# One decoder layer on one core: the second half of each expert's w_down split moves from VectorE to GpSimd

## The chip, the cores and the metric

The kernel runs on one core of one Trainium2 chip. The metric is the device time of one execution in microseconds (us); smaller is better. Of the engines, PE is TensorE, DVE is VectorE, ACT is ScalarE, POOL is GpSimd and SP is SyncE; SP, ACT and POOL also issue DMAs.

## What is computed

The reference is one step of a one-layer decoder on 1024 prompt rows and 32 sample rows: a mixer (Mamba-2 SSD heads and gated-MLP heads), a mixture of 16 experts, and a per-layer embedding. What the change touches is the mixture:

```python
for e in range(N_EXPERTS):
    hid = jax.nn.silu(t @ w_gate[e]) * (t @ w_up[e])
    y = y + comb[:, e:e + 1] * (hid @ w_down[e])
```

`comb` is zero but for two experts per row, so the kernel sorts the 1056 rows by expert and multiplies each row with its two experts alone. Everything is fp32. Matrix products are made of three products of rounded parts: a weight W is split into hi (W rounded to the type fp32r) and lo = W - hi, an activation likewise, and hi·hi + hi·lo + lo·hi is summed.

## The kernel before, in words

The program is written out by hand, one stream of instructions per engine, with semaphores between them. Its stages are the mixer in nine tiles of rows (to about 650 us), the routing (to 672 us), the experts (684 to 1138 us) and the closing stage (embedding, gate, final norm).

In the expert stage the rows stand in **blocks** of 128; every expert has one or more blocks, and `each_block` (L295) runs, on each engine, `one_block` for all blocks of expert e, with `splits` true for an expert's last block and `more` true for all experts but the last. In that last block, ACT and DVE make ready the weights of expert e + 1. Weights come in three pieces: `raw_gu[0]` and `raw_gu[1]` (halves of w_gate and w_up, 8 chunks each) and `raw_d` (w_down, 4 chunks of 128x1024). There is one buffer for each, and one for hi and lo (`w_hi`, `w_lo`, of which `d_hi` and `d_lo` are the w_down part).

- ACT makes the hi part of each chunk (L1471 for gate and up, L1476 for w_down) and counts `w_high` up; DVE follows with lo (L1187 and, through the helper `lo` of L1177, w_down) and counts `w_split` up. The chunks go in the order A0, A1, B, D0, D1 (4, 4, 8, 2 and 2 chunks). On ACT, A0 stands at the front of the block; A1 and B stand behind `b_xT` and `b_hidT(1)`; D0 and D1 come after the block's product with w_down is done (`down_done`), with the eviction of that product (`yb`, L1514) ahead of D0 and the `silu` of the next block's first half between D0 and D1.
- PE, in a block: gate and up for the two halves of the hidden units (96 products, L716 to L718), with the transposes of the first half's hidden rows; then `b_rows` (L726), which waits for the semaphore `gathered`, transposes the **next** block's input rows `xg` (8 transposes, L463) and counts `xTp_done` up; then the second half's hidden transposes, a wait until lo of w_down is there, and 24 products with w_down.
- POOL, in `gather` (L1715): waits for `xTp_done` (the buffer `xg` is free), copies a column of row numbers (L1720) and issues an indirect DMA (L1722) that gathers the 128 rows of the next block into `xg`. It does this once per block and nothing else in this stage.
- ACT's `b_xT` (L1479) and DVE's `b_xT` (L1194) take the transposed rows from PSUM, behind `xTp_done`.
- SP loads `raw_gu[0]`, `raw_gu[1]` and `raw_d` of the expert after next, each as soon as `w_split` tells that its buffer has been read.

So the gather for block k + 2 is issued when PE has transposed the rows of block k + 1, in the middle of block k, and it is needed one block later, in the middle of block k + 1.

Of the kernel before, what the change touches and what calls it, by code (L numbers as in the profile page):

```python
# [24 lines left out]
P = 128  # L25
# [27 lines left out]
def build(nc, i, o):  # L53
# [36 lines left out]
    with ExitStack() as ctx:  # L90
# [93 lines left out]
        STEPS = 2 * KC + DC  # L184
        SPLITS = {"A0": range(KC // 2), "A1": range(KC // 2, KC), "B": range(KC, 2 * KC), "D0": range(2 * KC, 2 * KC + DC // 2),
# [109 lines left out]
        def each_block(eng, one_block):  # L295

            eng.wait_ge(s("plan_ready"), 1)
# [17 lines left out]
        def _(sp):  # L317
# [79 lines left out]
            sp.wait_ge(s("plan_ready"), 1)  # L397
# [7 lines left out]
            with sp.Fori(1, NE) as e:  # L405
                done = sp.snap(STEPS * e)
                gate_up(e, 0, sp.snap(done - KC - DC))
                gate_up(e, 1, sp.snap(done - DC))
                down(e, done)

            for q in range(2):
                sp.wait_ge(s("w_split"), STEPS * NE - DC - (1 - q) * KC)
# [3 lines left out]
            sp.wait_ge(s("w_split"), STEPS * NE)  # L416
# [36 lines left out]
        def _(pe):  # L453
# [13 lines left out]
            pe.wait_ge(s("ident_ready"), 1)  # L467
            pe.wait_ge(s("rows_loaded"), 16 * 7)
            nc.tensor.transpose(bank[0][:, 0:NROWS], rowsT, ident[0:NROWS, 0:NROWS]).then_inc(s("cols_done"), 1)
# [5 lines left out]
            last.then_inc(s("conv_old_done"), 1)  # L475
            pe.wait_ge(s("ws_loaded"), 16)
            wn = cat.rearrange("p (h t) -> p h t", h=GMH)
            for hh in range(GMH):
                last = nc.tensor.transpose(bank[2 + hh // 4][:, (hh % 4) * P:(hh % 4 + 1) * P], wn[:, hh, :], ident[:, :])
                if hh % 4 == 3:  # L480
                    last.then_inc(s("wsT_done"), 1)
# [42 lines left out]
            def tile(t, n, p):  # L524
# [5 lines left out]
                if first:  # L530
                    pe.wait_ge(s("w_x_loaded"), 16)
                    pe.wait_ge(s("cols_ready"), 1)
                    pe.wait_ge(s("conv_old_ready"), 1)
                else:
                    pe.wait_ge(s("decay_ready"), p)
# [62 lines left out]
                if sample:  # L598
                    pe.wait_ge(s("ws_s_ready"), 1)
# [4 lines left out]
                if sample:  # L604

                    pe.wait_ge(s("states_loaded"), 16 * XC)
                    pe.wait_ge(s("xw_ready"), n)
                    for b in range(NSEQ):
                        if b >= 2:
                            pe.wait_ge(s("s_tr_ready"), b - 1)  # L610
                        for c in range(XC):
                            last = nc.tensor.transpose(bank[5 + 2 * (b % 2)][:, c * P:(c + 1) * P], s_nat[:, c, b, :], ident[:, :])
                        last.then_inc(s("s_trp_done"), 1)
                    pe.wait_ge(s("s_tr_ready"), NSEQ)
                    pe.wait_ge(s("ctm_ready"), 1)
# [42 lines left out]
            pe.wait_ge(s("wsT_ready"), 2)  # L658
            z_product(0, 1)
            tile(0, 1, 0)  # L660
            pe.wait_ge(s("w_r_ready"), 1)
# [6 lines left out]
            pe.wait_ge(s("bmm_ready"), 1)  # L668
# [21 lines left out]
            last.then_inc(s("finalp_done"), 1)  # L690


            pe.wait_ge(s("onehot_ready"), 1)
            for t in range(TILES):
                last = nc.tensor.matmul(bank[1][:, 0:NE], R["ones"], R["hot12"][:, t * NE:(t + 1) * NE], start=(t == 0), stop=(t == TILES - 1))
            last.then_inc(s("counts_done"), 1)
# [5 lines left out]
            last.then_inc(s("ranks_done"), 1)  # L702
            pe.wait_ge(s("final_ready"), 1)
            for c in range(2 * TILES):
                if c % TILES == 0:
                    pe.wait_ge(s("hot_ready"), c // TILES + 1)
# [3 lines left out]
            last.then_inc(s("tokens_done"), 1)  # L710
# [21 lines left out]
            def one_block(b, e, splits, more):  # L732
                n = pe.snap(b + 1)
                pe.wait_ge(s("xT_ready"), n)
                steps = STEPS * e if isinstance(e, int) else pe.snap(STEPS * e)
# [12 lines left out]
                pe.wait_ge(s("w_split"), steps + STEPS)  # L748
# [16 lines left out]
            SPLIT_PG = STEPS * NE + 2 * KC  # L765
            SPLIT_ALL = SPLIT_PG + PC

# [35 lines left out]
            pe.wait_ge(s("w_split"), SPLIT_ALL)  # L803
# [24 lines left out]
        def _(dve):  # L828
# [4 lines left out]
            dve.wait_ge(s("cols_done"), 1)  # L833
            V.tensor_copy(cols[:, :], bank[0][:, 0:NROWS]).then_inc(s("cols_ready"), 1)
            dve.wait_ge(s("conv_old_done"), 1)
            V.tensor_copy(conv_old.rearrange("p c q -> p (c q)"), bank[1][:, 0:CC * NSEQ * (TAPS - 1)]).then_inc(s("conv_old_ready"), 1)
            dve.wait_ge(s("incl_ready"), 1)
            for half in range(2):
                dve.wait_ge(s("wsT_done"), half + 1)
                V.tensor_tensor(wsT[:, 4 * half:4 * half + 4, :], bank[2 + half].rearrange("p (h t) -> p h t", h=4),  # L840
                                incl[:, :].unsqueeze(1).to_broadcast([P, 4, P]), ALU.mult).then_inc(s("wsT_ready"), 1)
# [37 lines left out]
            def tile(t, n, p):  # L879
# [108 lines left out]
                if sample:  # L988
                    for g in range(GROUPS):
                        ins = V.tensor_tensor(ctm[:, g, :, :], xcT[:, XC + GROUPS + g, 0:S].unsqueeze(1).to_broadcast([P, NSEQ, S]),  # L990
                                              seq_rows[:, :, :], ALU.mult)
                        if g == GROUPS - 1:
                            own.wait()
                            ins.then_inc(s("ctm_ready"), 1)
# [3 lines left out]
                    for g in range(GROUPS):  # L998
                        ins = V.tensor_tensor(bmm[:, g, :, :], bt[0:S, g * N:(g + 1) * N].unsqueeze(1).to_broadcast([S, NSEQ, N]),
                                              bc(seq_cols[:, :], S, NSEQ, N), ALU.mult)  # L1000
                        if g == GROUPS - 1:
                            ins.then_inc(s("bmm_ready"), 1)
# [45 lines left out]
            V.tensor_tensor(w_r, w_r, bc(cols[:, c_ffn:c_ffn + KC], P, KC, NG + NE), ALU.mult).then_inc(s("w_r_ready"), 1)  # L1048
# [55 lines left out]
            dve.wait_ge(s("iota_ready"), 1)  # L1104
# [18 lines left out]
            V.tensor_tensor(R["hot12"], R["hot"][:, 0:TILES * NE], R["hot"][:, TILES * NE:], ALU.add).then_inc(s("onehot_ready"), 1)  # L1123
# [3 lines left out]
            dve.wait_ge(s("counts_done"), 1)  # L1127
# [10 lines left out]
            V.tensor_copy(plan_u[:, NE:2 * NE], R["cnt"]).then_inc(s("plan_ready"), 1)  # L1138

            dve.wait_ge(s("ranks_done"), 1)  # L1140
# [18 lines left out]
            for q in range(2):  # L1159
                V.tensor_tensor(hs[:, q * TILES:(q + 1) * TILES], bc(R["mod"][:, q * TILES:(q + 1) * TILES], P, TILES, P),  # L1160
                                R["iota"].unsqueeze(1).to_broadcast([P, TILES, P]), ALU.is_equal).then_inc(s("hot_ready"), 1)
# [7 lines left out]
            dve.wait_ge(s("tokens_done"), 1)  # L1169
            V.tensor_copy(token_u[:, 0:BLOCKS], bank[2][:, 0:BLOCKS]).then_inc(s("tokens_ready"), 1)  # L1170
            dve.wait_ge(s("tokens_ready"), 1)
# [7 lines left out]
            def split(e, at):  # L1179
# [3 lines left out]
                for q in steps:  # L1183
# [8 lines left out]
                    ins.then_inc(s("w_split"), 1)  # L1192
# [24 lines left out]
            def one_block(b, e, splits, more):  # L1217
# [31 lines left out]
            for part in ("B", "D0", "D1"):  # L1249
                split(0, part)  # L1250
# [88 lines left out]
        def _(act):  # L1339
# [112 lines left out]
            act.wait_ge(s("finalp_done"), 1)  # L1452
# [130 lines left out]
            act.wait_ge(s("w_split"), STEPS * NE + 2 * KC + PC)  # L1583
# [31 lines left out]
        def _(pool):  # L1615
# [11 lines left out]
                            channel_multiplier=1).then_inc(s("ident_ready"), 1)  # L1627
# [3 lines left out]
                            channel_multiplier=1).then_inc(s("incl_ready"), 1)  # L1631
# [39 lines left out]
            for b in range(NSEQ):  # L1671
# [10 lines left out]
            pool.wait_ge(s("incl_ready"), 1)  # L1682
# [6 lines left out]
                            channel_multiplier=0).then_inc(s("seq_ready"), 1)  # L1689

            tile(0, 1, 0)
            with pool.Fori(1, NT - 1) as t:
# [19 lines left out]
                            channel_multiplier=-1).then_inc(s("iota_ready"), 1)  # L1712


            def gather(b, rows_used, before):  # L1715
# [3 lines left out]
                pool.wait_ge(s("tokens_ready"), 1)  # L1719
# [96 lines left out]
```

## Time and profile before

| what | value |
|---|---|
| runs shown | 1328.31, 1332.95, 1333.29 us; median 1332.95 |
| profiled execution, first to last instruction (its span) | 1329.0 us; no other time of this execution is listed |
| PE busy | 1211.2 us (91%) |
| DVE busy | 701.7 us (53%) |
| ACT busy | 505.0 us (38%) |
| POOL busy | 213.2 us (16%) |

In the expert stage PE is busy nearly all the time at the full clock. A busy share is an average over stages, so for this change only the rows between 672 and 1138 us say something. "Idle before" in a row is the time for which the engine stood still just ahead of the instruction, with the one who ended it.

### The profile page before, as it was taken

What the parts mean: (1) busy time and instruction counts of PE and PEld (TensorE: products, weight loads), DVE (VectorE), ACT (ScalarE), POOL (GpSimd) and SP (SyncE); (2) the same over time, 40 slices, a digit from 0 to 9 for tenths busy, and PEclk for the clock granted to TensorE, in tenths of its full rate; (3) what the DMA queues carried; (4) which work ended last, traced back from release to release, by engine and by line L of the source; (5) the groups of instructions that cost most, each with busy time, mean ns of one, the idle gap of its engine ahead of it and who ended that gap; (6) DMA issues with size and microseconds to landing.
All of it is one profiled execution on the core that took longest, in us unless ns stands there. A gap on an engine that the chain in (4) does not pass through costs nothing.

```text
span 1329.0 us, 17507 instructions
## 1 busy us (share of the span) xinstructions
PE 1211.2 (91%) x6065; PEld 860.7 (65%) x6066; DVE 701.7 (53%) x1343; ACT 505.0 (38%) x860; POOL 213.2 (16%) x336
## 2 busy tenths in 40 slices
PE   2999999999999999989659999999999999599886
PEld 1454555565655554435259899988989999477663
DVE  1344343434343434333665986599966662545454
ACT  0222222213131313121325875588855551433332
POOL 3320202020202020010100000000000000254452
PEclk9999999999999999998669999999999999799998
DMA  9700000000000000024394995599996564223320
GB/s 317 288 1 1 16 0 16 0 16 0 16 0 16 0 17 0 19 73 151 122 289 169 374 369 209 215 373 369 376 368 219 203 212 159 68 68 103 103 76 36
DMA packets 122092, 180.28 MB, mean 136 GB/s; under 512 B 7795, under 2 KB 96479, under 8 KB 122066
## 3 DMA queue, kind: packets, MB, share of 16 engines
q1 hardware_dynamic: 108078, 144.60, 31.9%
q0 software_dynamic: 6512, 21.77, 4.8%
q10 hardware_dynamic: 7476, 13.57, 2.7%
q8 instruction: 15, 0.25, 0.1%
q14 instruction: 11, 0.09, 0.0%
HBM read 151.96 MB, written 27.96 MB: 135 GB/s over the span
## 4 chain that ended last, share of the span: by engine, by line
PE 71%; DMA 7%; DVE 7%; ACT 5%; POOL 5%; issue 3%; ACTq 2%; SPq 0%; POOLq 0%; DVEq 0%
PE bank L457 36%; PE bank L716 10%; PE bank L718 9%; PE bank L717 9%; PE bank L463 4%; DMA raw_gu<-in_w_up 3%; DMA rows<-y_rows,index_u 3%; PE bank L629 1%; DVE w_lo L1187 1%; POOL work_c L1747 1%; POOL small L1636 1%; POOL small L1634 1%; ACT w_hi L1471 1%; DVE work L982 1%; ACT L1415 1%
## 5 line engine op out<-in xcount | busy, mean ns | idle before, releaser
L457 PE MATMUL bank<-weights,work 128*128 128x512 f32 (+3 forms) x1152 | 456.0, 553 | 1.9 <-DVE work L851 1.5
L457 PEld LDWEIGHTS bank<-weights,work 128*128 128x128 f32 (+1 forms) x1152 | 196.2, 182 | 242.4 <-issue 241.7
L716 PE MATMUL bank<-w_hi,xh 128*128 128x256 f32 x768 | 220.3, 287 | 2.7 <-DVE xl L1177 2.7
L718 PE MATMUL bank<-w_hi,xl 128*128 128x256 f32 x768 | 218.2, 284 | 0.0
L717 PE MATMUL bank<-w_lo,xh 128*128 128x256 f32 x768 | 218.2, 284 | 0.0
L1187 DVE SCALAR_TENSOR_TENSOR w_lo<-raw_gu,cols,w_hi 128x512 fp32r<-128x512 f32 x272 | 183.2, 746 | 8.9 <-ACT w_hi L1471 8.2
L1471 ACT ACTIVATE w_hi<-raw_gu,cols 128x512 fp32r<-128x512 f32 x272 | 170.5, 714 | 32.4 <-PE bank L718 19.0
L716 PEld LDWEIGHTS bank<-w_hi,xh 128*128 128x128 f32 x768 | 147.9, 193 | 4.2 <-issue 3.1
L717 PEld LDWEIGHTS bank<-w_lo,xh 128*128 128x128 f32 x768 | 148.1, 193 | 0.8
L718 PEld LDWEIGHTS bank<-w_hi,xl 128*128 128x128 f32 x768 | 147.9, 193 | 0.0
L1634 POOL TENSOR_TENSOR small<-small,norm_c 128x1 f32<-128x1 f32 (+1 forms) x54 | 24.2, 448 | 531.9 <-ACT work L1411 297.2
L716 PE MATMUL bank<-w_hi,hid_hi 128*128 128x512 f32 x192 | 78.5, 409 | 0.0
L1177 DVE TENSOR_TENSOR w_lo<-raw_d,w_hi 128x1024 fp32r<-128x1024 f32 x66 | 77.5, 1216 | 0.1
L885 DVE COPY work<-bank 128x512 f32<-128x512 f32 (+1 forms) x9 | 6.2, 690 | 132.8 <-PE bank L457 132.8
L717 PE MATMUL bank<-w_lo,hid_hi 128*128 128x512 f32 x192 | 75.0, 391 | 0.0
L718 PE MATMUL bank<-w_hi,hid_lo 128*128 128x512 f32 x192 | 75.0, 390 | 0.0
L1720 POOL COPY index_u<-token_u 128x1 uint32 (+1 forms) x25 | 4.9, 198 | 427.6 <-PE bank L463 405.8
L851 DVE TENSOR_TENSOR work<-bank,cols 128x512 f32<-128x512 f32 (+1 forms) x27 | 16.5, 640 | 99.1 <-PE bank L463 99.1
L1476 ACT ACTIVATE w_hi<-raw_d 128x1024 fp32r<-128x1024 f32 x66 | 66.0, 1050 | 7.0 <-DVE yb L1232 4.0
L716 PE MATMUL bank<-w_hi,a_hi 128*128 128x512 f32 (+1 forms) x144 | 58.3, 405 | 2.7 <-DVE a_lo L1177 2.7
L1386 ACT ACTIVATE work<-bank 128x512 f32<-128x512 f32 (+1 forms) x9 | 5.4, 596 | 142.4 <-PE bank L457 142.4
L717 PE MATMUL bank<-w_lo,a_hi 128*128 128x512 f32 (+1 forms) x144 | 56.8, 395 | 0.0
(285 smaller groups left out, 1660.6 us busy)
## 6 DMA issues: line engine op xcount, KB each, us to landing
raw_gu<-in_w_gate SPq DMA_DIRECT2D x32, 1024.0 KB, 7.5
raw_gu<-in_w_up SPq DMA_DIRECT2D x32, 1024.0 KB, 10.2
raw_d<-in_w_down SPq DMA_DIRECT2D x16, 2048.0 KB, 12.4
y_rows<-yb ACTq DMA_DIRECT2D x24, 512.0 KB, 6.3
weights<-in_w_in SPq DMA_DIRECT2D x3, 2048.0 KB, 15.6
weights<-in_w_in SPq DMA_DIRECT2D x1, 4096.0 KB, 21.7
weights<-in_w_out SPq DMA_DIRECT2D x1, 4096.0 KB, 25.4
m_rows<-work SPq DMA_DIRECT2D x8, 512.0 KB, 2.6
```

What stands on the lines that cost most here:

```text
L457: last = nc.tensor.matmul(out, lhs(k), rhs(k), start=(k == ks[0]), stop=(k == ks[-1]))
L463: last = nc.tensor.transpose(out[:, (c - lo) * P:(c - lo) * P + T], src[0:T, c * P:c * P + w], ident[0:T, 0:T])
L629: last = nc.tensor.matmul(bank[4][0:T, hh * HP:(hh + 1) * HP], dec[0:T, hh, 0:T], xdt[0:T, hh * HP:(hh + 1) * HP], start=True, stop=True)
L716: nc.tensor.matmul(out, lh(k), rh(k), start=(k == 0), stop=False)
L717: nc.tensor.matmul(out, lh(k), rl(k), start=False, stop=False)
L718: last = nc.tensor.matmul(out, ll(k), rh(k), start=False, stop=(k == (K or len(ks)) - 1))
L851: return V.tensor_tensor(dst[:, :, 0:T], src_bank.rearrange("p (c t) -> p c t", c=4)[:, :, 0:T], bc(cols[:, c0:c0 + 4], P, 4, T), ALU.mult)
L1177: return V.tensor_tensor(out, x, hi.bitcast(F32), ALU.subtract)
L1187: ins = V.scalar_tensor_tensor(out=gu_lo[:, k, :, cols_], in0=raw_gu[q // KC][:, k, :, :], scalar=gain(e, k), in1=gu_hi[:, k, :, cols_].bi ...
L1471: ins = A.activation(gu_hi[:, k, :, cols_], raw_gu[q // KC][:, k, :, :], ACT.Copy, scale=gain(e, k))
L1476: ins = A.activation(d_hi[:, ks, :], raw_d[:, ks, :], ACT.Copy)
L1634: own.did(G.tensor_tensor(var[0:T], sum_[0:T], norm_eps[count][0:T, :], ALU.add))
```

## The change

DVE no longer computes lo of w_down for the experts; POOL does, in a new `down_lo`, which it calls once ahead of the blocks for expert 0, and then behind `gather` in the last block of every expert for the next one. POOL's plain loop over blocks becomes `each_block`. The counts of w_split (20 per expert) are parted into `w_split` (16, gate and up) and `d_split` (4, w_down), and all who wait for w_down's lo wait for `d_split`. The w_ple split of the closing stage stays on DVE (`split(NE, "D0")`). Besides, several one-off semaphores outside the expert stage are merged into `masks_ready`, `consts_transposed`, `consts_ready`, `sample_ready`, `route_ready` and `route_done`, whose counts follow the order in which one engine reaches them. The core of the diff:

```diff
+        GUS = 2 * KC
...
             def down(e, done):
                 if done is not None:
-                    sp.wait_ge(s("w_split"), done)
+                    sp.wait_ge(s("d_split"), done)
...
             with sp.Fori(1, NE) as e:
-                done = sp.snap(STEPS * e)
-                gate_up(e, 0, sp.snap(done - KC - DC))
-                gate_up(e, 1, sp.snap(done - DC))
-                down(e, done)
+                done = sp.snap(GUS * e)
+                gate_up(e, 0, sp.snap(done - KC))
+                gate_up(e, 1, done)
+                down(e, sp.snap(DC * e))
...
-                pe.wait_ge(s("w_split"), steps + STEPS)
+                pe.wait_ge(s("d_split"), DC * e + DC if isinstance(e, int) else pe.snap(DC * e + DC))
...
-                    ins.then_inc(s("w_split"), 1)
+                    ins.then_inc(s("w_split" if q < 2 * KC else "d_split"), 1)
...
-                if more and splits:
-                    split(e + 1, "D0")
                 if more:
                     b_hid(dve.snap(n + 1), 0)
-                if more and splits:
-                    split(e + 1, "D1")
...
-            for part in ("B", "D0", "D1"):
-                split(0, part)
+            split(0, "B")
...
-            gather(0, None, None)
-            total = blocks_in_all(pool)
-            with pool.Fori(0, total) as b:
+            def down_lo(e):
+                done = STEPS * e + GUS if isinstance(e, int) else pool.snap(STEPS * e + GUS)
+                for ks in range(DC):
+                    pool.wait_ge(s("w_high"), done + ks + 1 if isinstance(e, int) else pool.snap(done + ks + 1))
+                    G.tensor_tensor(d_lo[:, ks, :], raw_d[:, ks, :], d_hi[:, ks, :].bitcast(F32), ALU.subtract).then_inc(s("d_split"), 1)
+
+            def one_block(b, e, splits, more):
                 n = pool.snap(b + 1)
                 gather(n, n, pool.snap(16 * n))
+                if splits and more:
+                    down_lo(pool.snap(e + 1))
+
+            gather(0, None, None)
+            down_lo(0)
+            each_block(pool, one_block)
```

POOL, the loop of the expert stage before: the wait for `xTp_done`, the copy of row numbers, the gather.

```order
L1727 ISA
L1718 REGISTER_ALU [waits xTp_done]
L1720 ISA [waits tokens_ready,gathered]
L1720 COPY index_u<-token_u 128x1
L1722 DMA xg<-m_rows,index_u 128x1024 [waits pool_own]
L49 ISA [waits pool_own]
L1727 ISA
L1727 COMPARE_AND_BRANCH
```

POOL now, the last block of an expert, from its wait to the branch that leads to the next expert (L1716 and L1718 are now the copy and the gather, L1725 is the subtraction):

```order
L1714 REGISTER_ALU [waits xTp_done]
L1716 ISA [waits route_ready,gathered]
L1716 COPY index_u<-token_u 128x1
L1718 DMA xg<-m_rows,index_u 128x1024 [waits pool_own]
...
L1725 TENSOR_TENSOR w_lo<-raw_d,w_hi 128x1024 [waits w_high]
L1724 REGISTER_ALU
L1725 TENSOR_TENSOR w_lo<-raw_d,w_hi 128x1024 [waits w_high]
L1724 REGISTER_ALU
L1725 TENSOR_TENSOR w_lo<-raw_d,w_hi 128x1024 [waits w_high]
L1724 REGISTER_ALU
L1725 TENSOR_TENSOR w_lo<-raw_d,w_hi 128x1024 [waits w_high]
L310 REGISTER_ALU
L310 COMPARE_AND_BRANCH
L303 TENSOR_LOAD plan_u
```

Four subtractions, each behind a wait for `w_high`, now stand between one block's gather and the next block's.

DVE, the end of an expert's last block, as a difference (L1232 evicts half of the product with w_down, L1215 is `b_hid` for the next block's first half):

```order
 L1232 COPY yb<-bank 128x512 [waits y_stored]
-L1184 REGISTER_ALU
-L1177 TENSOR_TENSOR w_lo<-raw_d,w_hi 128x1024 [waits w_high]
-L1184 REGISTER_ALU
-L1177 TENSOR_TENSOR w_lo<-raw_d,w_hi 128x1024 [waits w_high]
 L1212 ISA
 L1215 TENSOR_TENSOR sg<-bank,sg 128x256 [waits up_done,silu_ready]
```

Two subtractions ahead of `b_hid`, and two more behind it, leave DVE's stream.

## Rows read from the trace of the kernel before

**Rows 1.** Busy times by stretch: window, PE, PEld, DVE, ACT, POOL, clock, DMA.
```profile
1000.00:1060.00 60.00, 60.00 (x434) 56.02 (x433) 40.93 (x62) 36.26 (x62) 3.45 (x6) 1.00 0.60 204
```
**Rows 2.** Who waited for whom, PE, 690 to 1120 us: total, times, longest.
```profile
PE bank L463 <- DVE sg L1215: 8.4, 8, 1.4
```
**Rows 3.** Timeline of POOL: start, duration, instruction, idle before.
```profile
718.39 0.18 POOL L1720 COPY index_u<-token_u 128x1 uint32 x1 [16.94 <-PE bank L463]
...
757.03 0.18 POOL L1720 COPY index_u<-token_u 128x1 uint32 x1 [18.37 <-PE bank L463]
757.71 0.97 POOL L1722 DMA_INDIRECT xg<-m_rows,index_u  x1 [0.50 <-POOL index_u L1720]
...
795.53 0.18 POOL L1720 COPY index_u<-token_u 128x1 uint32 x1 [18.10 <-PE bank L463]
...
814.11 0.18 POOL L1720 COPY index_u<-token_u 128x1 uint32 x1 [16.94 <-PE bank L463]
...
1098.93 0.18 POOL L1720 COPY index_u<-token_u 128x1 uint32 x1 [16.94 <-PE bank L463]
```
**Rows 4.** Timeline of SP, its loads of w_down.
```profile
773.09 0.37 SPq L367 DMA_DIRECT2D raw_d<-in_w_down  x1
...
791.85 0.37 SPq L367 DMA_DIRECT2D raw_d<-in_w_down  x1
...
830.17 0.37 SPq L367 DMA_DIRECT2D raw_d<-in_w_down  x1
```
**Rows 5.** Timeline of ACT in a block that splits.
```profile
736.75 0.60 ACT L1481 ACTIVATE xh<-bank 128x512 fp32r<-128x512 f32 x1 [1.01 <-PE bank L463]
...
738.86 7.46 ACT L1471 ACTIVATE w_hi<-raw_gu,cols 128x512 fp32r<-128x512 f32 x12
...
746.70 1.99 ACT L1476 ACTIVATE w_hi<-raw_d 128x1024 fp32r<-128x1024 f32 x2
```
**Rows 6.** Timeline of PE: the transposes of gathered rows.
```profile
679.79 1.97 PE L463 MATMUL bank<-ident,xg 128*128 128x128 f32 x8 [7.96 <-DMA xg<-m_rows,index_u]
...
735.68 1.04 PE L463 MATMUL bank<-ident,xg 128*128 128x128 f32 x8
...
755.69 1.04 PE L463 MATMUL bank<-ident,xg 128*128 128x128 f32 x8
```
**Rows 7.** Two lines of POOL: count, ns min/median/max, first and last start.
```profile
L1747 POOL TENSOR_TENSOR work_c<-h,small x9: 1886/1896/1897, 1158.9 to 1299.7; 128x1024 f32<-128x1024 f32 x8, 32x1024 f32<-32x1024 f32 x1
L1652 POOL TENSOR_TENSOR work<-h,small x9: 1882/2202/2313, 140.5 to 643.6; 128x1024 f32<-128x1024 f32 x8, 32x1024 f32<-32x1024 f32 x1
```
**Rows 8.** Groups, 690 to 1130 us: w_down's lo on DVE: busy us, mean ns.
```profile
L1177 DVE TENSOR_TENSOR w_lo<-raw_d,w_hi 128x1024 fp32r<-128x1024 f32 x64 | 75.2, 1216 | 0.1
```
**Rows 9.** Timelines of POOL and DVE in the closing stage.
```profile
1185.40 1.02 POOL L1752 TENSOR_TENSOR small<-small 128x1 f32<-128x1 f32 x1 [7.01 <-ACT rows L1571]
1185.08 1.28 DVE L1264 SCALAR_TENSOR_TENSOR h<-rows,gates,h 128x1024 f32<-128x1024 f32 x1
```
**Rows 10.** DMA, 757 to 768 us, then 814 to 824 us: queue shares, gather's landing.
```profile
q1 hardware_dynamic: 2120, 3.70, 93.7%
xg<-m_rows,index_u POOLq DMA_INDIRECT x1, 7.5
...
q1 hardware_dynamic: 1051, 1.06, 31.0%
xg<-m_rows,index_u POOLq DMA_INDIRECT x1, 4.2
```
**Rows 11.** Busy times by stretch, around the first block; columns as in rows 1.
```profile
672.00:679.70 7.70, 0.00 (x0) 0.00 (x0) 5.52 (x9) 0.00 (x0) 1.32 (x2) 0.50 1.00 286
684.40:689.20 4.80, 4.72 (x22) 4.73 (x23) 4.80 (x8) 0.00 (x0) 0.00 (x0) 0.50 0.98 337
```
**Rows 12.** A line of POOL's queue, which reads a register: ns, columns as rows 7.
```profile
L292 POOLq TENSOR_LOAD <-plan_u x1: 1140/1140/1140, 672.5 to 672.5; - x1
```
**Rows 13.** Timeline of DVE at the first expert: parts A0 and A1.
```profile
672.71 5.39 DVE L1187 SCALAR_TENSOR_TENSOR w_lo<-raw_gu,cols,w_hi 128x512 fp32r<-128x512 f32 x8 [0.58 <-remote]
```

More of the change, by code:

```diff
@@ L295, in each_block @@
         def each_block(eng, one_block):
-            eng.wait_ge(s("plan_ready"), 1)
+            eng.wait_ge(s("route_ready"), 2)
             def expert(e, more):
@@ L395, in _ @@
             down(0, None)
-            sp.wait_ge(s("plan_ready"), 1)
+            sp.wait_ge(s("route_ready"), 2)
             total = blocks_in_all(sp)
@@ L415, in _ @@
                         "(k p) n -> p k n", p=P)).then_inc(s(f"gu{q}_loaded"), 16)
-            sp.wait_ge(s("w_split"), STEPS * NE)
+            sp.wait_ge(s("d_split"), DC * NE)
             sp.dma_start(raw_d[:, 0:PC, :], i["w_ple"][0].rearrange("(k p) n -> p k n", p=P)).then_inc(s("d_loaded"), 16)
@@ L464, in transposes @@
                 return last
-            pe.wait_ge(s("ident_ready"), 1)
+            pe.wait_ge(s("masks_ready"), 1)
             pe.wait_ge(s("rows_loaded"), 16 * 7)
-            nc.tensor.transpose(bank[0][:, 0:NROWS], rowsT, ident[0:NROWS, 0:NROWS]).then_inc(s("cols_done"), 1)
+            nc.tensor.transpose(bank[0][:, 0:NROWS], rowsT, ident[0:NROWS, 0:NROWS]).then_inc(s("consts_transposed"), 1)
             Q = NSEQ * (TAPS - 1)
@@ L474, in _ @@
                                            ident[32:32 + Q, 32:32 + Q])
-            last.then_inc(s("conv_old_done"), 1)
+            last.then_inc(s("consts_transposed"), 1)
             pe.wait_ge(s("ws_loaded"), 16)
@@ L480, in _ @@
                 if hh % 4 == 3:
-                    last.then_inc(s("wsT_done"), 1)
+                    last.then_inc(s("consts_transposed"), 1)
             def x_transposes(t, n):
@@ L531, in tile @@
                     pe.wait_ge(s("w_x_loaded"), 16)
-                    pe.wait_ge(s("cols_ready"), 1)
-                    pe.wait_ge(s("conv_old_ready"), 1)
+                    pe.wait_ge(s("consts_ready"), 1)
+                    pe.wait_ge(s("consts_ready"), 2)
                 else:
@@ L598, in tile @@
                 if sample:
-                    pe.wait_ge(s("ws_s_ready"), 1)
+                    pe.wait_ge(s("sample_ready"), 1)
                 for hh in range(GMH):
@@ L657, in _ @@
             pe.wait_ge(s("w_z_loaded"), 16)
-            pe.wait_ge(s("wsT_ready"), 2)
+            pe.wait_ge(s("consts_ready"), 4)
             z_product(0, 1)
             tile(0, 1, 0)
-            pe.wait_ge(s("w_r_ready"), 1)
+            pe.wait_ge(s("consts_ready"), 5)
             with pe.Fori(1, NT - 1) as t:
@@ L667, in _ @@
             pe.wait_ge(s("cbm_ready"), TILES)
-            pe.wait_ge(s("bmm_ready"), 1)
+            pe.wait_ge(s("sample_ready"), 3)
             state_update(0, None)
@@ L689, in _ @@
                 last = nc.tensor.transpose(bank[2][:, c * P:(c + 1) * P], state[:, c * P:(c + 1) * P], ident[:, :])
-            last.then_inc(s("finalp_done"), 1)
-            pe.wait_ge(s("onehot_ready"), 1)
+            last.then_inc(s("route_done"), 1)
+            pe.wait_ge(s("route_ready"), 1)
             for t in range(TILES):
                 last = nc.tensor.matmul(bank[1][:, 0:NE], R["ones"], R["hot12"][:, t * NE:(t + 1) * NE], start=(t == 0), stop=(t == TILES - 1))
-            last.then_inc(s("counts_done"), 1)
+            last.then_inc(s("route_done"), 1)
             nc.tensor.matmul(bank[0][:, 0:TILES * NE], R["incl"], R["hot12"], start=True, stop=False)
@@ L701, in _ @@
                                         stop=(d == TILES - 1))
-            last.then_inc(s("ranks_done"), 1)
+            last.then_inc(s("route_done"), 1)
             pe.wait_ge(s("final_ready"), 1)
@@ L709, in _ @@
                                         R["hot_block"][0:T, c * BLOCKS:(c + 1) * BLOCKS], start=(c == 0), stop=(c == 2 * TILES - 1))
-            last.then_inc(s("tokens_done"), 1)
+            last.then_inc(s("route_done"), 1)
             def product3(out, lh, ll, rh, rl, ks, K=None):
@@ L802, in _ @@
             c_embed(0, 1)
-            pe.wait_ge(s("w_split"), SPLIT_ALL)
+            pe.wait_ge(s("w_split"), GUS * NE + GUS)
+            pe.wait_ge(s("d_split"), DC * NE + PC)
             c_ple(0, 1)
@@ L830, in _ @@
             own = Own(dve, s("dve_own"))
[L833 to L837, printed above, removed]
+            dve.wait_ge(s("consts_transposed"), 1)
+            V.tensor_copy(cols[:, :], bank[0][:, 0:NROWS]).then_inc(s("consts_ready"), 1)
+            dve.wait_ge(s("consts_transposed"), 2)
+            V.tensor_copy(conv_old.rearrange("p c q -> p (c q)"), bank[1][:, 0:CC * NSEQ * (TAPS - 1)]).then_inc(s("consts_ready"), 1)
+            dve.wait_ge(s("masks_ready"), 2)
             for half in range(2):
-                dve.wait_ge(s("wsT_done"), half + 1)
+                dve.wait_ge(s("consts_transposed"), half + 3)
                 V.tensor_tensor(wsT[:, 4 * half:4 * half + 4, :], bank[2 + half].rearrange("p (h t) -> p h t", h=4),
-                                incl[:, :].unsqueeze(1).to_broadcast([P, 4, P]), ALU.mult).then_inc(s("wsT_ready"), 1)
+                                incl[:, :].unsqueeze(1).to_broadcast([P, 4, P]), ALU.mult).then_inc(s("consts_ready"), 1)
             own.did(V.memset(state, 0.0))
@@ L993, in tile @@
                             own.wait()
-                            ins.then_inc(s("ctm_ready"), 1)
+                            ins.then_inc(s("sample_ready"), 1)
                         else:
@@ L1122, in _ @@
             own.wait()
-            V.tensor_tensor(R["hot12"], R["hot"][:, 0:TILES * NE], R["hot"][:, TILES * NE:], ALU.add).then_inc(s("onehot_ready"), 1)
+            V.tensor_tensor(R["hot12"], R["hot"][:, 0:TILES * NE], R["hot"][:, TILES * NE:], ALU.add).then_inc(s("route_ready"), 1)
             bige = R["big"][:, 0:NE * MAXB].rearrange("p (e j) -> p e j", e=NE)
             tri = R["upto"].rearrange("p (e j) -> p e j", e=NE)
-            dve.wait_ge(s("counts_done"), 1)
+            dve.wait_ge(s("route_done"), 2)
             step(V.tensor_tensor(bige, bc(bank[1][:, 0:NE], P, NE, MAXB), R["first"][:, 0:MAXB].unsqueeze(1).to_broadcast([P, NE, MAXB]), ALU.is_gt))
@@ L1168, in _ @@
             step(V.memset(token_u[:, BLOCKS:], 0))
-            dve.wait_ge(s("tokens_done"), 1)
-            V.tensor_copy(token_u[:, 0:BLOCKS], bank[2][:, 0:BLOCKS]).then_inc(s("tokens_ready"), 1)
-            dve.wait_ge(s("tokens_ready"), 1)
+            dve.wait_ge(s("route_done"), 4)
+            V.tensor_copy(token_u[:, 0:BLOCKS], bank[2][:, 0:BLOCKS]).then_inc(s("route_ready"), 1)
+            dve.wait_ge(s("route_ready"), 5)
             own.restart()
@@ L1581, in c_fsq @@
                 A.activation(gate[0:T, :], hrow(t), ACT.Square, accum_out=ssf[0:T, :]).then_inc(s("ssf_ready"), 1)
-            act.wait_ge(s("w_split"), STEPS * NE + 2 * KC + PC)
+            act.wait_ge(s("w_split"), GUS * NE + GUS)
+            act.wait_ge(s("d_split"), DC * NE + PC)
             c_hsq(0, 1)
```

40 lines of the change are left out of this document (19 added, 21 removed).

## The prediction

> **What bounds the kernel now.** I read the busy times by stretch first: in the expert stage PE is busy for all of a 60 us stretch at the full clock, DVE and ACT for two thirds of it, POOL for 3.45 us [rows 1]. So the work to be moved is not on the engine that sets the pace. The waits of PE say what can be won: between 690 and 1120 us it stood still for DVE eight times, 8.4 us in all, ahead of the transposes of hidden rows [rows 2]. The timeline of POOL gives the beat: a copy of row numbers starts whenever PE has transposed a block's rows. A block that does not split follows the one before by 814.11 - 795.53 = 18.58 us, which is PE's own work; the blocks that I call **first blocks** (the first of each of the experts 1 to 15) take 18.6 to 20.0 us. From 718.39 to 1098.93 are 380.54 us and 20 intervals [rows 3]. SP's loads of w_down, one per expert, tell which are which: 18.8 us apart after an expert with one block, 38.3 after one with two [rows 4]; counted through, 15 of the 20 intervals end at a first block, and the other five take 18.6. The 15 are thus 380.54 - 5 x 18.59 = 287.6 us.
>
> Then I followed POOL's order. Its gather is idle-waiting for PE for 17 us of each beat [rows 3]: that slack is what the change spends. In the new order four subtractions stand between one block's gather and the next, and each waits for a hi chunk of w_down, which ACT makes only when the block's product is done. So the next gather can't leave in the middle of the block, when its buffer comes free, but only after ACT's D chunks and POOL's subtractions, well into the following block, where its rows are due.
>
> **The change part by part.** Let X be the end of PE's transposes of gathered rows; in one block that is 735.68 + 1.04 = 736.72, and the next such transposes start at 755.69, X + 19.0 (at PE's own pace 18.58 - 1.04 = 17.5) [rows 6].
>
> (1) X to the first hi chunk of w_down. ACT takes the transposed rows at once, then 12 chunks of gate and up (7.46 us), the eviction, and two D chunks from 746.70, 1.99 us the two: the first is there at 747.7, X + 11.0 [rows 5]. This chain starts from PE's transposes, so it moves with them. The other three hi chunks come as fast as POOL needs them or faster.
>
> (2) Four subtractions of 128x1024 on POOL, one after another. The nearest row is POOL's own product of that size, 1.90 us, and it has the same two operands in SBUF, though one is a single column; the longest POOL row of the size is 2.31 [rows 7]. I take 1.90: 7.6 us. The output type fp32r is new on POOL; the upper bound of 2.31 gives 9.2.
>
> (3) Copy to DMA issue: 757.71 - 757.03 = 0.7 us [rows 3].
>
> (4) The gather's way. It lands after 7.5 us while SP's queue holds the DMA engines 94% busy, after 4.2 us while that is 31% [rows 10]. SP's next load of w_down is released by the same fourth subtraction as the gather is, so the two run together: 7.5, with 4.2 as the lower bound.
>
> (5) The eight transposes: 1.04 us at the full clock, 1.97 where PE had stood still before [rows 6], with the granted clock at 0.50 in that idle stretch and for 4.8 us of dense work after it, the lower of the two levels (1.2 of 2.4 GHz) [rows 11]. PE will stand still for some 8 us each time, about as long as there: 1.97. The product behind it runs slower too, but it has room beside ACT's 11 us.
>
> The sum is a circle, X to X: 11.0 + 7.6 + 0.7 + 7.5 + 2.0 = 28.8 us for a first block, against 19.2 on average now. Fifteen times: 15 x 28.8 - 287.6 = **+144 us**.
>
> (6) Sharing between POOL and DVE. A one-column POOL operation that started inside a DVE operation with two SBUF inputs took 1.02 us, five times a copy's 0.18, and ended with it [rows 9, 3]. DVE's split of gate and up has two SBUF inputs, 5.39/8 = 0.67 us each [rows 13]. Nine of the 15 first blocks split again (experts with one block), and there DVE's A0 falls on POOL's last subtractions: one such operation each, 9 x 0.7 = +6 us (none: 0; one before every subtraction: 15 x 4 x 0.7 = 42). At the start POOL's four subtractions meet DVE's A0 and A1, and four of the eight can each wait 1.90 for POOL: 7.6 us against 5 us that DVE stands idle afterwards anyway, so +2.4 on the way to the first block. SBUF — State Buffer, of the Trainium skill, section "Who interferes with whom", says that such a pair excludes each other for a whole instruction; the row agrees (1.02 us, to the end of the DVE operation).
>
> (7) What DVE sheds: 64 subtractions, 75 us [rows 8], all beside PE's work. They come ahead of `b_hid` for the next block, but PE's waits for DVE arise behind A0, which waits for its own load; at most those 8.4 us go, and a first block that waits for its rows hides them anyway: 0. The merged semaphores, the other counts and PE's wait for `d_split` (lo is there before the gather even leaves) cost nothing: the same engine signals in the same order. At each expert POOL now reads two registers, the first of which took 1.14 us [rows 12]; they can run while the subtractions do: 0, or 2.3 each time, +34, if they can't.
>
> Sum against the profiled span: 1329.0 + 144 + 6 + 2.4 = 1482 us. The median of the runs stands 4.0 above that span; carried over, **1486 us**. GPSIMD Engine Reference, of the Trainium skill, section 3.1, gives 4497 ns for a two-input operation of 2048 columns; an estimate of half of it, 2.25 us, would add 15 x 4 x 0.35 = 21 us to the sum. It also calls GpSimd the wrong engine for ordinary elementwise work for its pace; by the rows the pace alone would fit into POOL's idle time, and it is the place in POOL's order that costs.
>
> **The rivals.**
> *A lighter gather.* With PE late, loads have more time per expert, so the gather may find the queues free: 4.2 instead of 7.5, 15 x 3.3 = 50 us less, 1436. For it: the light stretches exist. Against: the load released at the same moment.
> *A slower POOL.* Every subtraction waits for a DVE operation (+42 instead of +6) and the register reads are not hidden (+34): 1486 + 36 + 34 = 1556. For it: the blocked row of 1.02. Against: DVE's A0 is at most four operations and comes late.
> *Not slower.* If the gather still lands within X + 17.5, PE never waits, and DVE's relief takes first blocks to PE's own 18.59: 15 x 18.59 - 287.6 = -8.7, that is 1324. The place is the same circle: 11.0 + 4T + 0.7 + 4.2 must be below 17.5, so a subtraction must take T = 0.4 us. POOL's rows show 1.9, so only another order of POOL's stream would bring it.
>
> **How the numbers follow.** My forecast's mechanism with its sizes: 0.62. The lighter gather 0.15, the slower POOL 0.20, not slower 0.02, and 0.01 that the wait is covered by chance to within 0.5% (about what a measurement of this kernel can tell from no change). That gives faster 0.02, same 0.01, slower 0.97. The range reaches down past the lighter gather, 1436, by the 0.9 of a transpose at full clock for most blocks: 1425; and up to the slower POOL with some more from 2.31 per subtraction: 1565.
>
> **What would show it.** Right: POOL's line of 64 subtractions near 1.9 to 2.2 us; copies of row numbers some 29 us apart at 15 first blocks and 18.6 at the others; PE's longest wait now for `xg`, some 8 us a time and 15 times; the clock's row falling in the expert stage; DVE busy some 75 us less. Wrong: gathers that start before the last subtraction, PE still without gaps, or a beat near 24 us, which would mean that the chain of (1) or (4) is shorter than read.

## The result, and the profile after

The changed kernel takes 1522.22 us (median of 4 runs, 1520.92 to 1522.97) against 1331.01 before, a ratio of 1.1437 (95% interval 1.1413 to 1.1461). Forecast were 1486 us, in a range of 1425 to 1565. The span of the profiled execution rose from 1329.0 to 1520.2 us, by 191.2.

The page after, its first two parts (the second gives 40 equal slices of the span, in tenths):

```profile
PE 1240.5 (82%) x6065; PEld 887.7 (58%) x6066; DVE 676.5 (45%) x1279; ACT 504.1 (33%) x860; POOL 379.9 (25%) x401
...
PE   3999999999999998938667776667569777949887
...
PEclk9999999999999998858888888888879888979999
```

A slice is 38.0 us; the 18th holds the routing, and the experts begin in the 19th. From the 20th slice (722 us) to the 34th, in all but the 31st, PE is busy for 0.5 to 0.7 of the time, at a granted clock of 0.7 or 0.8; before, PE was busy in this stage at the full clock [rows 1]. DVE lost 64 instructions but only 25 us of busy time.

Who PE waited for, 690 to 1330 us (total, times, longest), the line that takes the place of [rows 2]:

```profile
PE bank L464 <- DMA xg<-m_rows,index_u: 167.2, 15, 12.5
```

Fifteen waits for gathered rows, one per first block, up to 12.5 us each; the eight waits for DVE are gone. The timeline of POOL through two first blocks and, below the dots, around a block that does not split (start, duration, idle before), to be held against [rows 3]:

```profile
732.76 10.66 POOL L1725 TENSOR_TENSOR w_lo<-raw_d,w_hi 128x1024 fp32r<-128x1024 f32 x4 [27.02 <-ACT w_hi L1471]
743.37 0.64 POOL L1716 COPY index_u<-token_u 128x1 uint32 x1
744.28 1.21 POOL L1718 DMA_INDIRECT xg<-m_rows,index_u  x1 [0.27 <-POOL index_u L1716]
764.64 10.65 POOL L1725 TENSOR_TENSOR w_lo<-raw_d,w_hi 128x1024 fp32r<-128x1024 f32 x4 [19.16 <-ACT w_hi L1471]
775.25 0.64 POOL L1716 COPY index_u<-token_u 128x1 uint32 x1
776.16 1.21 POOL L1718 DMA_INDIRECT xg<-m_rows,index_u  x1 [0.27 <-POOL index_u L1716]
...
837.70 0.19 POOL L1716 COPY index_u<-token_u 128x1 uint32 x1
838.16 0.98 POOL L1718 DMA_INDIRECT xg<-m_rows,index_u  x1 [0.27 <-POOL index_u L1716]
848.89 0.18 POOL L1716 COPY index_u<-token_u 128x1 uint32 x1 [9.74 <-PE bank L464]
```

POOL now stands still for ACT's hi chunk, not for PE, and the copy follows at the heels of the last subtraction. Only behind a block with no split (848.89) does POOL wait for PE again. PE waits for that gather, and ACT waits for PE, which closes the circle. First PE's row, then rows of ACT:

```profile
752.26 1.97 PE L464 MATMUL bank<-ident,xg 128*128 128x128 f32 x8 [12.19 <-DMA xg<-m_rows,index_u]
```

```profile
722.40 0.60 ACT L1476 ACTIVATE xh<-bank 128x512 fp32r<-128x512 f32 x1 [3.09 <-PE bank L464]
...
754.27 0.60 ACT L1476 ACTIVATE xh<-bank 128x512 fp32r<-128x512 f32 x1 [14.33 <-PE bank L464]
...
786.19 0.60 ACT L1476 ACTIVATE xh<-bank 128x512 fp32r<-128x512 f32 x1 [14.55 <-PE bank L464]
...
848.61 0.60 ACT L1476 ACTIVATE xh<-bank 128x512 fp32r<-128x512 f32 x1 [14.61 <-PE bank L464]
...
867.91 0.60 ACT L1476 ACTIVATE xh<-bank 128x512 fp32r<-128x512 f32 x1 [3.08 <-PE bank L464]
...
1289.70 0.60 ACT L1476 ACTIVATE xh<-bank 128x512 fp32r<-128x512 f32 x1 [14.69 <-PE bank L464]
```

ACT takes the transposed rows as soon as PE has them, so these starts are the X of the prediction. 754.27 to 786.19 is a beat of 31.9 us: 10.4 to POOL's first subtraction (764.64), 10.6 for the four subtractions, 0.9 to the DMA issue (776.16), 8.0 to its landing, 2.0 for the transposes. Over all 15 first blocks: 1289.70 - 722.40 = 567.3, less 98.1 for the five other blocks (19.3 for the one that ends at 867.91), is 469.2, or **31.3 us each against 19.2 before**: +181.6. The other blocks took 98.1 instead of 93.0 (+5), and the first of these starts, 722.40, is 4.3 us later than its counterpart in the trace of the kernel before, which is this row:

```profile
718.12 0.60 ACT L1481 ACTIVATE xh<-bank 128x512 fp32r<-128x512 f32 x1 [3.09 <-PE bank L463]
```

That is 191 of the 191.2 us.

### The profile page after: what moved, and what is told of

It reads as the page before. It is cut to its first block, busy times and chain, and to the rows that moved or that the text cites. A ratio compares the mean times of both kernels' runs of the same rounds, so it can differ in the third digit from the quotient of the medians.

```text
span 1520.2 us, 17649 instructions
## 1 busy us (share of the span) xinstructions
PE 1240.5 (82%) x6065; PEld 887.7 (58%) x6066; DVE 676.5 (45%) x1279; ACT 504.1 (33%) x860; POOL 379.9 (25%) x401
## 4 chain that ended last, share of the span: by engine, by line
PE 44%; issue 29%; POOL 9%; DMA 6%; DVE 5%; ACT 3%; POOLq 2%; ACTq 1%; SPq 0%; DVEq 0%
PE bank L458 31%; POOL w_lo L1725 4%; DMA xg<-m_rows,index_u 3%; PE bank L464 3%; PE bank L717 2%; DMA rows<-y_rows,index_u 2%; PE bank L718 2%; PE bank L719 2%; PE bank L630 1%; POOL xg L1718 1%; DVE w_lo L1187 1%; POOLq L303 1%; POOL work_c L1753 1%; DVE work L982 1%; ACT L1410 1%
## 5 line engine op out<-in xcount | busy, mean ns | idle before, releaser
L1725 POOL TENSOR_TENSOR w_lo<-raw_d,w_hi 128x1024 fp32r<-128x1024 f32 x64 | 161.5, 2557 | 340.4 <-ACT w_hi L1471 340.3
L1187 DVE SCALAR_TENSOR_TENSOR w_lo<-raw_gu,cols,w_hi 128x512 fp32r<-128x512 f32 x272 | 229.5, 913 | 29.5 <-ACT w_hi L1466 28.9
L464 PE MATMUL bank<-ident,xg 128*128 128x128 f32 x200 | 40.8, 371 | 175.2 <-DMA xg<-m_rows,index_u 175.2
L464 PEld LDWEIGHTS bank<-ident,xg 128*128 128x128 f32 x200 | 33.2, 193 | 178.4 <-DMA xg<-m_rows,index_u 178.4
L1177 DVE TENSOR_TENSOR xl<-bank,xh 128x512 fp32r<-128x512 f32 x50 | 32.2, 686 | 185.1 <-ACT xh L1478 185.1
L1476 ACT ACTIVATE xh<-bank 128x512 fp32r<-128x512 f32 x25 | 14.9, 598 | 253.6 <-PE bank L464 253.6
L717 PE MATMUL bank<-w_hi,hid_hi 128*128 128x512 f32 x192 | 85.8, 447 | 0.0
L718 PE MATMUL bank<-w_lo,hid_hi 128*128 128x512 f32 x192 | 80.5, 419 | 0.0
L719 PE MATMUL bank<-w_hi,hid_lo 128*128 128x512 f32 x192 | 79.3, 413 | 0.0
```

What stands on the lines that cost most here:

```text
L464: last = nc.tensor.transpose(out[:, (c - lo) * P:(c - lo) * P + T], src[0:T, c * P:c * P + w], ident[0:T, 0:T])
L717: nc.tensor.matmul(out, lh(k), rh(k), start=(k == 0), stop=False)
L718: nc.tensor.matmul(out, lh(k), rl(k), start=False, stop=False)
L719: last = nc.tensor.matmul(out, ll(k), rh(k), start=False, stop=(k == (K or len(ks)) - 1))
L1177: return V.tensor_tensor(out, x, hi.bitcast(F32), ALU.subtract)
L1187: ins = V.scalar_tensor_tensor(out=gu_lo[:, k, :, cols_], in0=raw_gu[q // KC][:, k, :, :], scalar=gain(e, k), in1=gu_hi[:, k, :, cols_].bi ...
```

## The experiments

The theory is the prediction's circle: what costs is **where the next gather stands in POOL's stream**, behind four subtractions that wait for ACT. The rival: GpSimd is a slow engine for such work and blocks DVE, wherever the gather stands. One run leaves nothing of the change but its semaphores and its loop, and one leaves the wait alone; three more vary the number of chunks on POOL (4 or 2) with the gather behind or ahead.

### No subtraction on POOL

DVE's D0 and D1 come back, POOL only gathers; the new loop over experts and the new semaphores stay.

```diff
             def one_block(b, e, splits, more):
                 n = pool.snap(b + 1)
                 gather(n, n, pool.snap(16 * n))
-                if splits and more:
-                    down_lo(pool.snap(e + 1))
...
-            down_lo(0)
```

> The changed kernel with lo of w_down given back to DVE; POOL only gathers, but keeps the new loop over experts, and the parted and merged semaphores stay. Circle theory (the gather stands behind the subtractions, and those behind ACT's D chunks): the time of the kernel before, 1331 us within 0.5%, no wait of PE for xg. Rival (the new loop's register reads on POOL or the merged semaphores cost): clearly above, each register read of 1.14 us between a free buffer and the gather would still fit into 17 us of slack, so a rise would have to come from the semaphores.

1330.52 us, a ratio to before of 0.9999 (0.9983 to 1.0015). The parted and merged semaphores and the register reads cost nothing.

### The wait alone, in the same place

As the run before, but `down_lo` still waits, for all four hi chunks, and computes nothing.

```diff
-                for ks in range(DC):
-                    pool.wait_ge(s("w_high"), done + ks + 1 if isinstance(e, int) else pool.snap(done + ks + 1))
-                    G.tensor_tensor(d_lo[:, ks, :], raw_d[:, ks, :], d_hi[:, ks, :].bitcast(F32), ALU.subtract).then_inc(s("d_split"), 1)
+                pool.wait_ge(s("w_high"), done + DC if isinstance(e, int) else pool.snap(done + DC))
...
-            down_lo(0)
```

> DVE subtracts all four chunks as before; POOL does no subtraction, but still waits for the fourth hi chunk of the next expert ahead of the next gather. Circle theory: the beat of a first block is 14.1 (transposes to the fourth hi chunk) + 0.3 + 0.7 + 7.0 + 2.0 = 24.1 us, 15 x 24.1 - 287.6 = +74: 1405 us, without any work of POOL. Rival (pace and blocking): 1331 us, since POOL does nothing.

1457.31 us, ratio 1.0938 (1.0897 to 1.0979): two thirds of the whole loss without one subtraction on POOL. The rival falls here. The size was 52 us more than expected, and the chain of work that ended last in this run shows why, from ACT's last hi chunk to PE's transposes (start, duration, what; POOLq is POOL's queue):

```profile
761.77 1.02 ACT w_hi L1476
...
763.14 0.53 POOLq L303
763.71 0.15 POOLq L303
...
764.02 0.29 POOLq L304
764.34 0.16 POOLq L304
...
765.11 0.74 POOL index_u L1721
...
766.07 7.98 DMA xg<-m_rows,index_u
...
774.09 1.97 PE bank L464 x8
```

Between the chunk (762.79) and the copy (765.11) lie 2.3 us in which POOL's queue reads the next expert's two registers and branches; with nothing to subtract there is nothing to hide them (2.2 to 2.6 us at the 15 experts). The gather took 8.0 instead of the 7.0 that I had put in. From the transposes to the fourth hi chunk it is 14.1 us, as put in, so that the beat is 14.1 + 2.3 + 1.0 + 8.0 + 2.0 = 27.4 us, not 24.1.

### Two chunks on POOL, gather behind

POOL subtracts the chunks of D0, DVE those of D1, in the changed kernel's order.

```diff
...
                 if more:
                     b_hid(dve.snap(n + 1), 0)
+                if more and splits:
+                    split(e + 1, "D1")
...
-            split(0, "B")
+            for part in ("B", "D1"):
+                split(0, part)
...
-                for ks in range(DC):
+                for ks in range(DC // 2):
```

> The changed kernel's order (gather behind the subtractions), but POOL subtracts only two of the four chunks (D0), DVE the other two (D1). Circle theory: the beat of a first block is 10.4 + 2 x 2.45 + 0.7 + 7.7 + 2.0 = 25.7 us, 15 x 25.7 - 287.6 = +98, and 2 at the start: 1431 us. Rival (pace and blocking alone): the loss halves too, 1425 us, but then the run with the gather first and two chunks would show the same; the pair tells.

1462.28 us, ratio 1.0992 (1.0940 to 1.1045). The direction is the circle's, with 31 us more than expected. Most of that is in the beat, which is 27.4 us in this trace instead of 25.7: the way from the copy's start to the DMA's issue takes 1.45 us instead of 0.7, and the gather lands 8.4 us after its issue instead of 7.7. POOL's timeline:

```profile
757.42 5.09 POOL L1728 TENSOR_TENSOR w_lo<-raw_d,w_hi 128x1024 fp32r<-128x1024 f32 x2 [19.23 <-ACT w_hi L1474]
762.46 1.18 POOL L1719 COPY index_u<-token_u 128x1 uint32 x1
763.91 1.68 POOL L1721 DMA_INDIRECT xg<-m_rows,index_u  x1 [0.27 <-POOL index_u L1719]
```

and DVE's at the same time:

```profile
760.21 4.53 DVE L1177 TENSOR_TENSOR w_lo<-raw_d,w_hi 128x1024 fp32r<-128x1024 f32 x2
764.66 2.73 DVE L1187 SCALAR_TENSOR_TENSOR w_lo<-raw_gu,cols,w_hi 128x512 fp32r<-128x512 f32 x4
```

While DVE works through operations with two SBUF inputs, the copy takes 1.18 instead of 0.18 and the DMA's issue 1.68 instead of 0.97 [rows 3], and DVE's two subtractions take 4.5 us instead of the 2 x 1.2 of [rows 8]. The issue starts at 763.91 inside DVE's second subtraction, of which 0.83 us are left (to 764.74), and is 0.71 longer than elsewhere. At all 15 first blocks of this run it takes 1.68 us.

### Four chunks on POOL, gather ahead

POOL gathers in the first block of each expert before it subtracts for that expert.

```diff
...
+            def expert(e, lo_here):
...
+                gather(n, n, pool.snap(16 * n))
+                if lo_here:
+                    down_lo(e)
+                with pool.If(count > 1):
+                    with pool.Fori(1, count) as j:
+                        n2 = pool.snap(first + j + 1)
+                        gather(n2, n2, pool.snap(16 * n2))
+
+            expert(0, False)
+            with pool.Fori(1, NE) as e:
+                expert(e, True)
```

> All four subtractions stay on POOL, but behind the gather of the next block instead of ahead of it (they run in the first block of the expert that needs them). Circle theory: the gathers leave on time and PE no longer waits for xg; what is left is lo of w_down coming late, 10.4 + 10.3 = 20.7 us after the transposes against about 19 when PE asks for it, and DVE's A0 held up by POOL: some 2.5 us at 9 first blocks, 1.7 at 6, and 4 at the start: 1368 us. Rival (GpSimd's slow subtractions and their blocking of DVE are what costs, wherever the gather stands): near 1520 us.

1367.30 us, ratio 1.0261 (1.0235 to 1.0288). The same 64 subtractions on the same engine, and 155 of the 191 us are gone. Who PE waits for in the expert stage:

```profile
PE bank L464 <- DVE sg L1215: 27.0, 9, 4.4
...
PE bank L717 <- POOL w_lo L1725: 6.5, 6, 1.4
```

No wait for `xg`. Most of what is left is of the kinds that were expected: lo of w_down comes late six times (6.5 us), and `b_hid`, which stands behind A0 on DVE, keeps PE waiting 27.0 us where it was 8.4 [rows 2]. Together with a start of the stage that is some 4.6 us late that makes 30 of the 38 us between the two profiled spans (1367.2 and 1329.0). The other 8 were not expected and stand in PE's own work. From the second transposes of gathered rows to the last ones, PE did the same products at a granted clock of 0.98 instead of 1.00 and was busy 8.3 us longer (window, PE, PEld, DVE, ACT, POOL, clock, DMA; this run, then the kernel before):

```profile
704.10:1173.76 469.66, 436.15 (x3040) 404.76 (x3037) 271.92 (x405) 277.81 (x465) 179.61 (x106) 0.98 0.73 254
```

```profile
699.48:1135.80 436.32, 427.83 (x3039) 397.70 (x3036) 308.91 (x465) 277.70 (x465) 26.81 (x46) 1.00 0.78 274
```

### Two chunks on POOL, gather ahead

This joins the edits of the two runs before.

> Gather first as in the run before, and POOL subtracts only two of the four chunks (D0), DVE the other two (D1). Circle theory: lo is complete before PE asks for it (10.4 + 4.9 = 15.3 us against 19), and POOL is done before DVE's A0 begins at 16.6: 1331 us within 0.5%, up to 2 us of delay at the start. Rival (pace and blocking): half of the loss, about 1425 us.

1339.71 us, ratio 1.0057 (1.0040 to 1.0075). Most of the loss is gone, but not all: the ratio's interval leaves out 1, and the time lies just outside the 0.5% that was expected. POOL and DVE now subtract at the same time:

```profile
748.95 4.78 POOL L1728 TENSOR_TENSOR w_lo<-raw_d,w_hi 128x1024 fp32r<-128x1024 f32 x2 [10.25 <-ACT w_hi L1474]
```

```profile
751.43 4.50 DVE L1177 TENSOR_TENSOR w_lo<-raw_d,w_hi 128x1024 fp32r<-128x1024 f32 x2
755.86 2.73 DVE L1187 SCALAR_TENSOR_TENSOR w_lo<-raw_gu,cols,w_hi 128x512 fp32r<-128x512 f32 x4
```

DVE's D1, 2.35 us in the kernel before, takes 4.50, and A0 behind it is late by as much; PE waited 15.4 us for `b_hid`, 7 more than before, and the kernel is 8.7 us slower. Handing over two chunks saves DVE nothing: it is busy for 703.0 us in this run, against 701.7 before.

The changed kernel and five runs in one table (us; the kernel before took 1330 to 1331 beside them):

| chunks on POOL | gather behind them | gather ahead |
|---|---|---|
| 4 | 1522 | 1367 |
| 2 | 1462 | 1340 |
| 0 | 1457 (the wait alone) | 1331 |

The lowest two rows of the first column lie close together since the run with the wait alone waits for the fourth hi chunk, the one with two chunks for the second.

### What makes a subtraction 2.3 us

In a kernel with all subtractions on DVE, POOL runs five forms of a 128x1024 operation three times each when all else is done (`h` is overwritten then, and its rows are no longer read).

```diff
+            for q in range(3):
+                own.did(G.tensor_tensor(ht(2), ht(0), ht(1), ALU.subtract))
+                own.wait()
...
+                own.did(G.tensor_tensor(ht(3).bitcast(F32R), ht(0), ht(1), ALU.subtract))
...
+                own.did(G.tensor_tensor(ht(4).bitcast(F32R), ht(0), one, ALU.subtract))
...
+                own.did(G.tensor_tensor(ht(5), ht(0), one, ALU.subtract))
...
+                own.did(G.tensor_tensor(ht(6), ht(0), ht(1), ALU.mult))
```

> The kernel with DVE's subtractions, and at its very end, when all other engines are done, POOL runs five forms of a 128x1024 operation three times each on rows of h: subtract with two full operands to fp32, the same to fp32r, subtract of a broadcast column to fp32r, the same to fp32, and a product of two full operands to fp32. If the type fp32r is what makes the subtraction 2.3 instead of 1.9 us, the second and third take 2.3 and the rest 1.9; if the full second operand is, the first, second and fifth take 2.3 and the others 1.9. The end of the program is longer by some 32 us, nothing else changes.

The groups of that stretch (busy us, mean ns):

```profile
L1800 POOL TENSOR_TENSOR h<-h 128x1024 f32<-128x1024 f32 x3 | 7.0, 2338 | 1.5 <-DVE rows L1302 1.4
L1803 POOL TENSOR_TENSOR h<-h 128x1024 fp32r<-128x1024 f32 x3 | 7.0, 2338 | 0.2
L1812 POOL TENSOR_TENSOR h<-h 128x1024 f32<-128x1024 f32 x3 | 7.0, 2338 | 0.2
L1806 POOL TENSOR_TENSOR h<-h,small 128x1024 fp32r<-128x1024 f32 x3 | 5.7, 1892 | 0.2
L1809 POOL TENSOR_TENSOR h<-h,small 128x1024 f32<-128x1024 f32 x3 | 5.7, 1892 | 0.2
```

A full second operand makes it 2.34 us, a broadcast column 1.89; the type of the result (fp32 or fp32r) and the operation (a subtraction or a product) make no difference in these rows.

### A try to beat the kernel before

PE's last waits were for `b_hid` behind A0. Two runs put A0 behind it, on ACT and DVE: one on the kernel before, one on the kernel with two chunks on POOL and the gather ahead.

```diff
                 n = dve.snap(b + 1)
-                if splits:
-                    split(e + 1, "A0")
                 b_hidT(0, dve.snap(2 * n))
                 b_hid(n, 1)
+                if splits:
+                    split(e + 1, "A0")
```

> The kernel before, with A0 of the next expert's gate and up moved behind silu and b_hid of the block's second half, on ACT and on DVE. Theory: PE's only waits in the expert stage are for that b_hid, which stands behind A0 on DVE and A0 behind its load; 8.4 us in eight waits, so 1331 - 8 = 1323 us. Rival (A0 then delays the transposed rows, A1, B and with them the next loads, and the time comes back as waits for those): 1331 us or more.

> The kernel with the gather first and two chunks subtracted on POOL (D0), with the same move of A0. Theory: what that kernel loses against the one before (7.6 us) is DVE's A0 and D1 held up by POOL ahead of b_hid, so with A0 behind b_hid it loses nothing: as the run above, 1323 us within 0.5%. Rival (POOL's blocking costs through another way, b_xT or A1): 7 us above the run above.

1334.94 us, ratio 1.0040 (1.0027 to 1.0052), and 1338.20 us, ratio 1.0055 (1.0043 to 1.0067). Both theories of a gain fell. In each run PE waits for the lo part of the hidden rows instead, 0.9 us at each of the 15 splitting blocks:

```profile
PE bank L716 <- DVE hid_lo L1177: 13.2, 15, 0.9
```

This is the first of the two; the second has the same 13.2. The wait moved from `b_hid` to the next DVE step behind A0 and grew from 8.4 to 13.2 us. So the best kernel of this study is the one before.

## Why the prediction was right, and where its sizes were off

**What bounds it**: right. POOL's 17 us of idle time per beat were the slack that was spent; with the wait alone in the gather's way the kernel lost 126 us.

**(1)** 11.0 us from the transposes to the first hi chunk: measured 10.4 (754.2 to 764.64). The block that 11.0 was read from has a wait of ACT for PE, 0.6 us, ahead of the second half's hidden rows; the first blocks of the changed kernel have none. Over 15 beats this took back 9 us of what the other terms had too little.

**(2)** This is the step that failed in size. "I take 1.90" rested on the nearest POOL row, whose second operand is a single column; with a full one it takes 2.34 alone. The upper bound, 9.2 us for four, was too low as well. The 60 subtractions in the expert stage took 152.3 us in all, 10.2 per expert and not 7.6: 15 x 2.55 = 38 us, of which 6 are those that the forecast had put under (6). The 32 that remain are the largest part of the 38 that are missing between the sum, 1482, and the span, 1520.2. The estimate from GPSIMD Engine Reference, of the Trainium skill, section 3.1, half of its 4497 ns or 2.25 us, was closer to the 2.34 measured.

**(3), (4)** 0.7 and 7.5: measured 0.5 to 0.9, and 7.6 to 8.6 with a median of 8.0 at the 15 first blocks, 8 us in all. The load of w_down starts with the gather, as foreseen (743.45 us, against 744.28), and the lighter gather did not come.

**(5)** Right: 1.97 us. The clock stands at 0.50, the lower of its two levels, while PE waits and transposes, and 0.93 is its mean over the 5.8 us behind (window, PE, PEld, DVE, ACT, POOL, clock, DMA):

```profile
747.00:754.20 7.20, 1.94 (x9) 1.94 (x10) 0.00 (x0) 0.00 (x0) 0.00 (x0) 0.50 0.65 259
754.20:760.00 5.80, 5.80 (x27) 4.82 (x26) 4.47 (x8) 5.70 (x11) 0.00 (x0) 0.93 0.00 0
```

The five blocks behind a first block, which I had put down as unchanged, took 19.6 us instead of 18.6, 5 us in all. They paid for a lower clock: PE is busy without a gap in each of them, at a granted clock of 0.90 to 0.96, while the last stretch of the stage has 1.00 and takes 18.55 us for the same work. One of the five, then that last stretch:

```profile
898.60:918.46 19.86, 19.86 (x135) 18.50 (x134) 6.24 (x11) 5.68 (x11) 1.15 (x2) 0.92 0.16 53
1308.65:1327.20 18.55, 18.55 (x135) 17.21 (x133) 6.23 (x11) 5.68 (x11) 1.14 (x2) 1.00 0.16 57
```

**(6)** Right, and in size too: POOL's four subtractions take 10.2 to 10.7 us at the nine first blocks where DVE's A0 stands beside them, and 9.7 to 9.8 at the other six; 9 x 0.67 = 6 us. On the way to the first block it was +4.3 against +2.4. There DVE's A0 and A1 took 14.91 us instead of the 5.39 of [rows 13], 9.5 more and not 7.6, with the same 2.3 instead of 1.90 for each of four subtractions:

```profile
672.57 14.91 DVE L1187 SCALAR_TENSOR_TENSOR w_lo<-raw_gu,cols,w_hi 128x512 fp32r<-128x512 f32 x8 [0.58 <-remote]
```

**(7)** PE was not helped, as said. But "DVE busy some 75 us less" was wrong: 25. DVE's part A0 beside POOL shows it:

```profile
769.29 7.22 DVE L1187 SCALAR_TENSOR_TENSOR w_lo<-raw_gu,cols,w_hi 128x512 fp32r<-128x512 f32 x4 [2.64 <-ACT w_hi L1466]
...
862.07 2.74 DVE L1187 SCALAR_TENSOR_TENSOR w_lo<-raw_gu,cols,w_hi 128x512 fp32r<-128x512 f32 x4 [0.50 <-ACT w_hi L1466]
```

The first row stands beside POOL's last subtractions, the second beside none: 7.2 against 2.7 us for the same four operations. The group's mean over 272 went from 746 to 913 ns, 45 us of held-up time that counts as busy. SBUF — State Buffer, of the Trainium skill, section "Who interferes with whom", has a DVE instruction with two SBUF inputs contend with a GpSimd instruction that reads SBUF; these rows agree, 7.22 against 2.74 us.

The register reads were hidden behind the subtractions, as assumed, since the copy follows the last of them without a gap; the run with the wait alone shows their price, 2.3 us, where nothing hides them.

The 4.0 us that were carried over from span to median came out as 2.0 (1520.2 to 1522.22).

**The rivals.** "A lighter gather" and "not slower" did not come. The time lies midway between the forecast, 1486, and "a slower POOL", 1556, but neither condition of that rival came: the sharing cost 6 us, as in the forecast, and the register reads were hidden. What was slower was the subtraction by itself, 2.34 us alone.

## What to carry to other kernels

An engine with 16% busy time may still carry something that others wait for: before work is put on it, ask what stands behind the new work in its stream, and what the new work itself waits for. Here the gather that had 17 us of slack was put behind a wait for the end of the block, and that wait alone cost two thirds of the loss (126 of 191 us); the same subtractions behind the gather cost 36 us. And where POOL and DVE both read two operands from SBUF at the same time, the one waited for the other in these traces (7.2 instead of 2.7 us for DVE's A0), so moving such work off DVE freed less of DVE than its length: 25 of 75 us.

## What I had not expected of the hardware

- On POOL a 128x1024 operation with a full second operand takes 2.338 us, with a broadcast column 1.892, for both types of the result (fp32 and fp32r); a product with a full operand takes as long as a subtraction.
- The issue of an indirect DMA on POOL took 1.68 us where it started with 0.83 us left of a DVE operation with two SBUF inputs, 1.21 where 0.35 were left (the changed kernel at 776.16), and 0.97 beside none; that the one caused the other is seen from these times alone.
- POOL's two register reads with their branches took 2.2 to 2.6 us at the 15 experts of the run with the wait alone; in the changed kernel, where subtractions stand ahead of them, the copy follows without a gap.
